# Overflow blocks of a mixture-of-experts layer: nested conditions, and a combination by feature group

## The diff under test

It does two things. On every engine each overflow block now stands inside the condition of the block before it, so that the fifteen conditions are nested. And the combination is reordered: `yl` is now four buffers, one for each token block, loaded with two DMAs of 1 MB each and without waits between them; ScalarE makes the first weighted row, VectorE adds the other three; TensorE first puts the biases into eight banks, one for each feature group of 128 features (all 512 tokens), then adds the transposed sums of one token block after the other; VectorE adds each whole bank into `xT`.

```diff
--- before.py
+++ after.py
@@ -54,7 +54,7 @@
     "act.now_and_then": (
         "a.ln", "a.rstd", "m.ln", "m.rstd", "cond.s", "a.lame", "a.ysq", "a.yroot", "a.lgate", "a.ltanh",
         "a.lexp", "a.lsqrt", "a.gsig", "a.dgx", "a.dl", "a.ckk", "a.cv", "a.glow", "a.crs", "a.gabs",
-        "a.gln", "a.qexp", "a.kexp", "a.eb", "a.hroot", "m.rowA", "m.gexp", "m.gmT", "l.nqk", "l.nqs",
+        "a.gln", "a.qexp", "a.kexp", "a.eb", "a.hroot", "m.rowA", "m.y0", "m.gexp", "m.gmT", "l.nqk", "l.nqs",
         "l.nqq", "l.cmp", "l.kvk", "l.kvv", "l.kwk", "l.kwv", "l.kwg", "l.kT", "l.cxA", "l.cmq", "l.czs",
         "l.cks", "l.ckq", "l.kc", "l.nzs", "l.cpe", "l.cpq", "l.sbt", "l.ga", "l.ks", "l.kq", "l.sin",
         "l.cos", "l.sqA", "l.ln", "l.rstd", "l.hh", "l.k", "l.sv", "l.gb", "l.zh", "l.mh"
@@ -1147,7 +1147,7 @@
     wlo = [sb(f"wl{i}", [128, 2048], stack=arena_h) for i in range(4)]
     arena_h.close()
     arena_h = ExitStack()
-    yl = sb("yl", [128, 4096], stack=arena_h)
+    yl = [sb(f"yl{i}", [128, 4096], stack=arena_h) for i in range(NB)]
     arena_h.close()
     arena.close()
     io32 = C("iota", 0, 32)
@@ -1314,28 +1314,31 @@
             pe_turn_h(e, n)
         pe_down(e, NE - 1)
         pe_overflow(e)
+        pe_combine(e)
+
+    def pe_combine(e):
+
         e.wait_ge(*on("bdn"))
         e.wait_ge(*on("m.gmT"))
-        for n in range(2 * NB):
-            blk, hf = divmod(n, 2)
-            b = banks[n]
-            if n == 0:
-                e.wait_ge(*on("m.oA", NE - 1))
-                e.wait_ge(*on("m.oV", NE - 1))
-            e.wait_ge(*on("m.ys", 4 * blk + 3))
-            for k in range(4):
-                f = 512 * hf + 128 * k
-                mm(e, b[:, blk_(k)], ysum[blk][:, f:f + 128], ident, True, False)
-                ins = mm(e, b[:, blk_(k)], bdn[:, f:f + 128], gmT[:, blk_(blk)], False, True)
-            ins.then_inc(up("m.cb", n), 1)
+        e.wait_ge(*on("m.oA", NE - 1))
+        e.wait_ge(*on("m.oV", NE - 1))
+        for f in range(8):
+            mm(e, banks[f][:, :], bdn[:, blk_(f)], gmT[:, :], True, False)
+        for blk in range(NB):
+            e.wait_ge(*on("m.ys", 3 * blk + 2))
+            for f in range(8):
+                ins = mm(e, banks[f][:, blk_(blk)], ysum[blk][:, blk_(f)], ident, False, blk == NB - 1)
+                if blk == NB - 1:
+                    ins.then_inc(up("m.cb", f), 1)
 
     def pe_overflow(e):
         e.wait_ge(*on("m.ovi"))
         nov = e.value_load(ovi[0:1, 31:32], min_val=0, max_val=NOV)
         e.wait_ge(*on("m.oA", NE - 1))
         e.wait_ge(*on("m.oV", NE - 1))
-        for ob in range(NOV):
-            with e.If(nov > ob):
+        with ExitStack() as within:
+            for ob in range(NOV):
+                within.enter_context(e.If(nov > ob))
                 e.wait_ge(*on("o.hot", ob))
                 for blk in range(NB):
                     ins = mm(e, banks[6][:, 0:2], ms[1][:, blk_(blk)], ms[0][:, 296 + 2 * blk:298 + 2 * blk], blk == 0, blk == 3)
@@ -1447,6 +1450,10 @@
                     up("m.hh", 2 * n + hf), 1)
         act_down(e, NE - 1)
         act_overflow(e)
+        e.wait_ge(*on("og", NE - 1))
+        for blk in range(NB):
+            e.wait_ge(*on(f"yl{blk}a", blk))
+            act(e, ysum[blk][:, :], yl[blk][:, 0:D], ACT.Copy, scale=gt[:, blk, 0:1]).then_inc(up("m.y0", blk), 1)
 
     def act_down(e, n):
         for pc in range(4):
@@ -1682,25 +1690,18 @@
                 dve_low(e, hs[:, 1024 * hf:1024 * hf + 1024], pm.at(("h", 2 * n + hf)), "m.hh", "m.hl", 2 * n + hf)
         dve_down(e, NE - 1)
         dve_overflow(e)
-        e.wait_ge(*on("og", NE - 1))
         for blk in range(NB):
-            for j in range(4):
-                src = yl[:, D * j:D * j + D]
-                e.wait_ge(*on(f"yl{j}", blk))
-                if j == 0:
-                    ts(e, ysum[blk][:, :], src, gt[:, blk, 0:1], ALU.mult).then_inc(up("m.ys", 4 * blk), 1)
-                else:
-                    e.wait_ge(*on("m.ys", 4 * blk + j - 1))
-                    stt(e, ysum[blk][:, :], src, gt[:, blk, j:j + 1], ysum[blk][:, :], ALU.mult, ALU.add).then_inc(
-                        up("m.ys", 4 * blk + j), 1)
-        for n in range(2 * NB):
-            blk, hf = divmod(n, 2)
-            e.wait_ge(*on("m.cb", n))
-            for k in range(4):
-                f = 4 * hf + k
-                ins = stt(e, xT[:, f, blk_(blk)], banks[n][:, blk_(k)], modT[:, 40 + f:41 + f], xT[:, f, blk_(blk)],
-                          ALU.mult, ALU.add)
-            ins.then_inc(up("m.x", n), 1)
+            e.wait_ge(*on("m.y0", blk))
+            for j in range(1, 4):
+                if j == 2:
+                    e.wait_ge(*on(f"yl{blk}b", blk))
+                if j > 1:
+                    e.wait_ge(*on("m.ys", 3 * blk + j - 2))
+                stt(e, ysum[blk][:, :], yl[blk][:, D * j:D * j + D], gt[:, blk, j:j + 1], ysum[blk][:, :], ALU.mult,
+                    ALU.add).then_inc(up("m.ys", 3 * blk + j - 1), 1)
+        for f in range(8):
+            e.wait_ge(*on("m.cb", f))
+            stt(e, xT[:, f, :], banks[f][:, :], modT[:, 40 + f:41 + f], xT[:, f, :], ALU.mult, ALU.add).then_inc(up("m.x", f), 1)
 
     def dve_down(e, n):
         for pc in range(4):
@@ -1814,10 +1816,9 @@
         e.wait_ge(*on("m.pc", NP - 1))
         yd = yrd.rearrange("(n p j) d -> n p (j d)", p=128, j=4)
         for blk in range(NB):
-            for j in range(4):
-                if blk:
-                    e.wait_ge(*on("m.ys", 4 * blk - 4 + j))
-                e.dma_start(yl[:, D * j:D * j + D], yd[blk, :, D * j:D * j + D]).then_inc(up(f"yl{j}", blk, by=16), 16)
+            for hf, half in enumerate("ab"):
+                e.dma_start(yl[blk][:, 2 * D * hf:2 * D * hf + 2 * D], yd[blk, :, 2 * D * hf:2 * D * hf + 2 * D]).then_inc(
+                    up(f"yl{blk}{half}", blk, by=16), 16)
 
     def pool_down(e, n):
         for pc in range(4):
```

## The program it belongs to

```python
def moe(h, router_w, router_b, w_up, b_up, w_down, b_down):
    ...
    top_vals, top_idx = lax.top_k(logits, TOP_K)          # TOP_K = 4
    gates = jax.nn.softmax(top_vals, axis=-1)
    ...
    def expert_block(args):                               # 128 rows of one expert
        e, xb = args
        hu = xb @ w_up[e] + b_up[e]
        g = jnp.minimum(hu[:, :D_FF], SWIGLU_LIMIT)
        lin = jnp.clip(hu[:, D_FF:], -SWIGLU_LIMIT, SWIGLU_LIMIT)
        glu = g * jax.nn.sigmoid(SWIGLU_ALPHA * g)
        return ((lin + 1.0) * glu) @ w_down[e] + b_down[e]

    y_rows = lax.map(expert_block, (blk_expert, x_rows)).reshape(n_rows, d)
    y = jax.ops.segment_sum(y_rows * row_gate[:, None], row_tok, num_segments=t + 1)[:t]

# in the block:
    y = moe(h, router_w[l], router_b[l], exp_w_up[l], exp_b_up[l], exp_w_down[l], exp_b_down[l])
    x = x + g2[:, None, :] * y
```

## Where the time went without the edit

| | |
|---|---|
| time, median of 3 runs | 3426.05 us (3420.05 to 3426.61) |
| the profiled execution's own time | 3425.15 us |
| its span | 3423.3 us |
| mean granted TensorE clock | 0.893 |
| busy: TensorE matmul / VectorE / ScalarE / GpSimd | 87% / 62% / 42% / 18% |
| 2000 to 2054 us: TensorE / VectorE busy | 0.00 / 18.83 us |
| 2054 to 2070 us: TensorE / VectorE busy | 0.00 / 0.00 us |
| 2070 to 2118 us: TensorE / VectorE busy | 46.34 / 9.01 us |

### One profiled run, no edit

The page is one execution under the profiler, slowest core; times in us unless marked ns, Lnnn a source line. Parts: engine busy times, 40 slices in busy tenths (PEclk is TensorE's granted clock), DMA queues, the critical chain, the costliest instruction groups (busy, mean ns, idle before and its releaser), DMA issues.

```text
span 3423.3 us, 34901 instructions
## 1 busy us (share of the span) xinstructions
PE 2965.5 (87%) x13175; PEld 2215.8 (65%) x13175; DVE 2113.6 (62%) x2994; ACT 1422.6 (42%) x1800; POOL 625.8 (18%) x275
## 2 busy tenths in 40 slices
PE   3996897699999979999999736988899989789998
PEld 2455664577777757777777524775677768566776
DVE  4246632798899889988988642365544434654443
ACT  1134221366666656666666411333233223433331
POOL 0203400132333323333332220100000200000002
PEclk7995568699999999999999865998899999789999
DMA  6222202389999979999999760212011222111111
GB/s 226 74 87 74 99 1 85 141 326 337 343 333 336 342 266 338 332 331 344 337 337 337 260 224 1 95 67 74 25 50 50 89 91 79 50 50 50 50 50 50
DMA packets 250420, 584.67 MB, mean 171 GB/s; under 512 B 7952, under 2 KB 19216, under 8 KB 249584
## 3 DMA queue, kind: packets, MB, share of 16 engines
q1 hardware_dynamic: 235568, 531.91, 43.3%
q0 software_dynamic: 13040, 41.30, 3.2%
q10 hardware_dynamic: 1616, 8.82, 0.6%
HBM read 565.23 MB, written 25.69 MB: 173 GB/s over the span
## 4 chain that ended last, share of the span: by engine, by line
PE 54%; DVE 23%; ACT 8%; DMA 7%; issue 7%; ACTq 0%; DVEq 0%; SPq 0%; POOLq 0%; POOL 0%
PE ps L149 52%; DVE t_wl L153 9%; DMA t_w<-in_exp_w_up 5%; ACT t_wh L169 5%; DVE t_ms L161 2%; PE ps L2073 1%; DVE t_ms L157 1%; DVE t_a L161 1%; DVE t_xt L153 1%; DVE t_s L2672 1%; ACT t_s L169 1%; DMA t_yl<-yrd 1%; ACT L169 1%; ACT t_a L169 1%; DVE t_cst L153 1%
## 5 line engine op out<-in xcount | busy, mean ns | idle before, releaser
L149 PE MATMUL ps<-t_wh,t_xt 128*128 128x512 f32 x3168 | 1060.6, 407 | 87.1 <-DVE t_wl L153 66.4
L153 DVE TENSOR_TENSOR t_wl<-t_w,t_wh 128x2048 fp32r<-128x2048 f32 x330 | 815.3, 2518 | 98.3 <-ACT t_wh L169 98.3
L149 PEld LDWEIGHTS ps<-t_wh,t_xt 128*128 128x128 f32 x3168 | 600.4, 190 | 256.1 <-issue 49.8
L169 ACT ACTIVATE t_wh<-t_w 128x2048 fp32r<-128x2048 f32 x396 | 731.7, 1916 | 33.9 <-DMA t_w<-in_exp_w_up 18.2
L149 PE MATMUL ps<-t_wl,t_xt 128*128 128x512 f32 x1584 | 627.1, 396 | 0.0
L153 POOL TENSOR_TENSOR t_wl<-t_w,t_wh 128x2048 fp32r<-128x2048 f32 x66 | 348.0, 5273 | 551.7 <-ACT t_wh L169 551.7
L149 PE MATMUL ps<-t_hh,t_ph 128*128 128x512 f32 x800 | 329.9, 412 | 28.7 <-DVE t_hl L153 22.5
L149 PEld LDWEIGHTS ps<-t_wl,t_xt 128*128 128x128 f32 x1584 | 300.3, 190 | 65.9
L149 PE MATMUL ps<-t_hl,t_ph 128*128 128x512 f32 x800 | 322.2, 403 | 0.0
L149 PE MATMUL ps<-t_hh,t_pl 128*128 128x512 f32 x800 | 321.5, 402 | 0.0
L153 POOL TENSOR_TENSOR t_pl<-t_w,t_ph 128x1024 fp32r<-128x1024 f32 (+1 forms) x32 | 76.0, 2374 | 1127.1 <-ACT t_ph L169 1127.1
(11 more groups left out here) (375 smaller groups left out, 4050.2 us busy)
## 6 DMA issues: line engine op xcount, KB each, us to landing
t_w<-in_exp_w_up SPq DMA_DIRECT2D x132, 2048.0 KB, 9.2
t_w<-in_exp_w_down SPq DMA_DIRECT2D x66, 2048.0 KB, 9.1
t_w<-in_w_in SPq DMA_DIRECT2D x27, 2048.0 KB, 7.6
t_w<-in_ada_w SPq DMA_DIRECT2D x12, 2048.0 KB, 7.9
t_w<-in_w_out SPq DMA_DIRECT2D x6, 2048.0 KB, 7.6
t_yl<-yrd POOLq DMA_DIRECT2D x16, 512.0 KB, 6.6
t_w<-in_cmp_w SPq DMA_DIRECT2D x4, 2048.0 KB, 8.4
xd<-t_xT ACTq DMA_DIRECT2D x2, 2048.0 KB, 6.3
```

What stands on the lines that cost most here:

```text
L149: return e.matmul(out, lhsT, rhs, start=start, stop=stop, skip_group_check=True)
L153: return e.tensor_tensor(out, a, b, op)
L169: return e.activation(out, a, f, bias=bias, scale=scale, accum_out=acc)
```

## Measured

Change in run time: -2.2%.

The changed kernel takes 3348.27 us (median of 4 runs, 3347.04 to 3349.36) beside 3425.47 us for the kernel before in the same comparison: a ratio of 0.9778, 95% interval [0.9761, 0.9795], 77.2 us less. The forecast was 3361 us, 3344 to 3376. One of the seven runs of the kernel before that the experiments are compared with took 4913.37 us at a granted clock of 0.546; the ratios leave it out, and it moves that set's median by 0.4 us.

A forecast was written before the change was run, and what follows sets the result against it. With TensorE's walk gone, DMA was to bound the stretch: start near 2008, 37 us of loads, about 9 us behind them, block end near 2054 instead of 2118; 64 to 66 us gained, so 3361 us, range 3344 to 3376.

The forecast's parts named there:

- TensorE's idle time is the walk, about 5 us for each skipped block: Before TensorE's first combining matmul: 70.72 us idle without releaser, read as stepping through fourteen skipped blocks, about 5 us each.
- The rival: Idle time is instruction fetching whatever the jumps; TensorE still at 2070, end near 3428 us; within 0.2% 0.02, slower 0.03.
- VectorE walks too, but TensorE's walk is the one left bare: After the last overflow block: VectorE idles 20.72 us, sums until 2053.74; TensorE arrives only at 2070.48.
- The 16.7 us that the prediction called bare: Part of TensorE's walk left uncovered after VectorE's last sum at 2053.74, before TensorE's first combining matmul at 2070.48.
- Nesting leaves one jump, 5 us are allowed for it, the rows start near 2008: After the memset ending at 2003.93: one jump per engine instead of fourteen, 5 us allowed, loading started near 2008.
- The new limit is DMA: In the combination after the change, loading 8.4 MB of rows beside three 2 MB weight loads sets the end.
- 14.7 MB at 400 GB/s, so the last rows land after 37 us: Rows plus three weight loads share the stretch; started near 2008, the last rows land near 2045.
- the 64 us of the sum: Transformer block's end moves from 2118 to near 2054; predicted gain 64 to 66 us.
- weights that give way, at 80 us: If weight loads yield to the row loads, the gain grows to about 80 us.
- About 9 us from the last row to the end of the block: Two sums of 1.28 us, one or two matmuls of about 0.36, eight additions of at most 1.13, with handoffs.
- What follows moves with it: Work after the transformer block waits for its end and should move with it, a gain of 64 to 66 us.

## Review

### Why the prediction was right, and where its size was off

The main cause of the 77.2 us is TensorE's walk through fourteen overflow blocks that didn't run: time in which it steps past skipped blocks and nothing releases it. In the kernel before, TensorE began to combine 66.6 us after the last overflow block that ran had ended, and in the changed kernel 3.9 us after it. With the nested conditions alone the kernel took 3368.87 us (56.4 us less), with the new combination alone 3403.92 us (21.4 us less).

"The stretch" below goes from the end of the last overflow block that runs to the end of the transformer block, the last addition into xT. It took 114.05 us before and 38.91 us after.

- **TensorE's idle time is the walk, about 5 us for each skipped block: right, but a block costs less.** With the new combination and fifteen blocks behind one another TensorE arrived 65.3 us after the last block that ran, with eight blocks 38.3 us, 3.9 us for each block left out. The rival, idle time that no change of the conditions would move, fell with that. The prediction divided the whole idle time by fourteen; at 3.9 us the skips make 54 of the 65.3 us, and what the other 11 are stays open.
- **VectorE walks too, but TensorE's walk is the one left bare: right.** With the conditions nested on TensorE alone and the other four engines walking, VectorE sat idle 18.5 us and the kernel still took 3352.39 us, 73 of the 77 us gained. The 16.7 us that the prediction called bare, from VectorE's last sum to TensorE's start, aren't what the walk cost, though: with the nested conditions alone TensorE started 13.5 us after the last overflow block, on the first token block's sums, and the stretch was 53 us shorter.
- **Nesting leaves one jump, 5 us are allowed for it, the rows start near 2008: too long.** GpSimd, which issues the rows, had little to walk: with 14 skips its first row load started 3.3 us after the last block's end, with the change 1.1 us after it, where the sum had put about 4.
- **The new limit is DMA: right.** In the changed kernel the row loads are 25.2 us of the chain that ends the stretch.
- **14.7 MB at 400 GB/s, so the last rows land after 37 us: the step that failed in size.** The rate was nearly right; the order was not. The sum put the rows behind all three weight loads, as if the rows finished last. In the changed kernel the rows took 28.9 us, 8.1 less, and only 2.65 MB of 6.29 MB of weights went through in that time; 8.39 + 0.05 + 0.06 + 2.65 MB in 29.5 us is 378 GB/s. The third weight load's issue itself took 21.9 us on SyncE, and at most 3.4 us when the weights were issued behind the rows; why isn't shown. The 8.1 us and the 2.9 us by which the rows started sooner are the 11 us between the 64 us of the sum and the 75.1 us by which the stretch became shorter. The prediction had named weights that give way, at 80 us; they gave way in part.
- **About 9 us from the last row to the end of the block: right, in part by luck.** From 2030.50 to 2039.38 it took 8.9 us. The terms as listed, two sums of 1.28 us, two matmuls of 0.36 and eight additions at their bound of 1.13, make 12.3 us; an addition took 0.67 us.
- **What follows moves with it: right.** From the end of the block to the end of the span it is 1306.9 us after and 1305.3 before.

The prediction counted one gain and didn't divide it between the parts. With the nested conditions alone the stretch took 61.0 us, since 64 small multiplications (128 records) kept TensorE busy for 46.3 us at a granted clock of 0.50. With both parts, TensorE does 14 us of its work, the biases, in larger matmuls while rows load, and the new row loads bring the last rows 30.0 us after the last overflow block instead of 37.8. What stays behind the last sum is 3.8 us of TensorE, overlapped by 5.4 us of additions. So beside nesting the new combination is worth 22.1 us of the stretch (61.0 and 38.9), as the end moves from TensorE's work to the rows. Without nesting it was worth 22.2 us (114.05 and 91.9) in another way: TensorE's work behind its walk fell from 46.3 us at a clock of 0.50 to 22.7 us at a mean of 0.68. That the two parts add so closely is luck as far as these runs show. What the buffers, ScalarE's first weighted row and the order of the matmuls are worth each wasn't measured apart.

The Trainium skill ("Runtime: NRT & Kernel Launch", section "Instruction fetch mechanics") says that a taken branch to a target outside the instructions already fetched forces a DMA fetch before execution goes on. The trace agrees as to the loads: between 1999 and 2072 us the kernel before loaded 19 instruction packets of 16 KB on one queue, the new combination with eight blocks behind one another 10, the kernels with nested conditions 3. That a load is what each skip waited for is read from these counts and wasn't tested apart.

### What to carry to other kernels

Conditional blocks one after the other cost an engine a jump for each block that doesn't run, and here the cost was larger on the engine with more code in a block (0.15 us on GpSimd, 3.9 us on TensorE); if a false condition makes all later ones false, nest them, so that one jump leaves them all. Look for this as idle time with no releaser behind the last block that ran, on every engine, and ask which of the walks is the last to end. Once such a wait is gone, size the transfers behind it by which queue finishes first, not by their sum alone, and test a better order by the start of the next stage, since time won in one stretch can be lost in the next.

### What the runs showed of the hardware

- Skipping a block took TensorE 3.9 us (27.0 us more for seven blocks more; the 66.6 us of the kernel before, shared among its fourteen, would be 4.8, with the part in them that doesn't grow with the blocks), and GpSimd about 0.15 us. The chain of waits of the new combination without nesting shows two such steps of GpSimd:

```profile
2004.17 0.04 POOLq L1829
2004.21 0.11 issue
2004.32 0.04 POOLq L1829
2004.36 0.11 issue
```

  In the kernel's source a block holds 5 operations of GpSimd and 168 matmuls and transposes of TensorE.
- A 2 KB load (the positions) took 1.86 us in the kernel with the nested conditions alone, when the weight loads had landed, 2.34 us in the changed kernel, when they had nearly ended, and 4.93 us in the midst of them.
- Row loads of 1 MB, eight issued within 4.3 us, moved at about 340 GB/s alone (8.39 MB in 24.5 us) and, beside weight loads, took 71% of the engines' time to the weights' 23%.
